# Reordering the compressed branch, the maxima and the turns in the sparse attention of a four-layer decoder trunk

### What is the reference?

```python
s_c = einsum('bgrqd,bgkd->bgrqk', qn, k_cmp) * scale      # 31 compressed keys
p_c = masked_softmax(s_c, cmp_end[None, :] <= t[:, None])
o_c = einsum('bgrqk,bgkd->bgrqd', p_c, v_cmp)
...
o_s = softmax over the selected blocks (with 8 blocks and n_sel = 8: all causal keys) @ v
o_w = softmax over the window of 512 keys @ v
return gc[..., 0:1] * o_c + gc[..., 1:2] * o_s + gc[..., 2:3] * o_w
```

### Which lines change?

Only the order of instructions changes. TensorE: at every 8th unit the turn of unit u comes right after the scores, ahead of the projection step; cmp_turn moves from v % 16 == 1 to v % 16 == 0; the value projection's turn (values_turn) from v = 19 to v = 17. ScalarE: the high part of the turned compressed probabilities comes one unit sooner, the high part of the turned values at w = 2 in place of 5 (w is u % 8). VectorE: unit_max(u+2) comes before unit_inverse(u+1); unit_lo(u-1) comes after item_dve, cmp_mask, cmp_difference and cmp_gate; cmp_scale moves from u % 16 == 0 to w == 7 before it; cmp_lo moves from u % 16 == 2, behind unit_lo, to u % 16 == 0, ahead of unit_lo.

```diff
--- before.py
+++ after.py
@@ -733,7 +733,7 @@
 
                         item_copy(g + 1, v // 8)
                     unit_hi(u, w % 4)
-                    if u % 16 == 1:
+                    if u % 16 == 0:
 
                         act.wait_ge(s_ct, u // 16 + 1)
                         nc.scalar.activation(pcs[0:2 * CS, u // 16 % 2, :], ps[0:2 * CS, BX, :], ACT.Copy).then_inc(s_cc, 1)
@@ -741,7 +741,7 @@
                         head_copy(u // 8 - 1, 4 * (u // 8), BO + (u // 8 - 1) % 2)
                     if w == 4 and u > 8:
                         head_hi(u // 8 - 1, oh)
-                    if turned and w == (5 if item[1] == 1 else 3):
+                    if turned and w == (2 if item[1] == 1 else 3):
                         item_hi(*item)
                     if u // 8 < NSA_ITEMS - 2 and w == 4:
                         c = 4 + 4 * (g + 1) + v // 8
@@ -1142,6 +1142,9 @@
                     u = 32 * g + v
                     if u + 2 < NSA_UNITS:
                         nsa_scores(u + 2)
+                    if v % 8 == 0:
+
+                        turn(u, v % 4)
                     if g < GROUPS - 1:
                         n = 4 * (g + 1) + v // 8
                         if v % 8 == 0:
@@ -1159,10 +1162,11 @@
                         cmp_scores(u // 16 + 1)
                     if u % 2 and u >= 3:
                         nsa_pv((u - 3) // 2)
-                    turn(u, v % 4)
-                    if v % 16 == 1:
+                    if v % 16 == 0:
                         cmp_turn(u // 16)
-                    if v == 19 and g < GROUPS - 1:
+                    if v % 8:
+                        turn(u, v % 4)
+                    if v == 17 and g < GROUPS - 1:
 
                         pe.wait_ge(s_cl, u // 16 + 1)
                         values_turn(g + 1)
@@ -1543,27 +1547,28 @@
                     turned = v < 8 or g < GROUPS - 1
                     j = u // 16 + 1
                     following = H % 2 == 1 and H + 1 < HEADS
+                    if u + 2 < NSA_UNITS:
+                        unit_max(u + 2, (u + 2) % 4)
+                    if w == 7 and following:
+                        cmp_inverse(j)
                     if u + 1 < NSA_UNITS:
                         unit_inverse(u + 1)
-                    if u + 2 < NSA_UNITS:
-                        unit_max(u + 2, (u + 2) % 4)
-                    if u:
-                        unit_lo(u - 1, (u - 1) % 4)
-                    if turned and w == (6 if item[1] == 1 else 2):
+                    if turned and w == (3 if item[1] == 1 else 2):
                         item_dve(*item)
                     if w == 4 and following:
                         cmp_mask(j)
                     if w == 5 and following:
                         cmp_difference(j)
+                    if w == 7 and following:
+                        cmp_gate(j)
+                    if u % 16 == 0:
+                        cmp_lo(u // 16)
+                    if u:
+                        unit_lo(u - 1, (u - 1) % 4)
                     if w == 6 and following:
                         cmp_sum(j)
                     if w == 7 and following:
-                        cmp_inverse(j)
-                        cmp_gate(j)
-                    if u % 16 == 0 and u:
-                        cmp_scale(u // 16)
-                    if u % 16 == 2:
-                        cmp_lo(u // 16)
+                        cmp_scale(j)
                     if w == 3 and u > 8:
                         head_add(H - 1, BO + (H - 1) % 2)
                     if w == 5 and u > 8:
```

### Where does the old version spend its time?

The page is one execution under the profiler, slowest core; times in us unless marked ns, Lnnn a source line. Parts: engine busy times, 40 slices in busy tenths (PEclk is TensorE's granted clock), DMA queues, the critical chain, the costliest instruction groups (busy, mean ns, idle before and its releaser), DMA issues.

```text
span 1414.0 us, 20012 instructions
## 1 busy us (share of the span) xinstructions
PE 1355.5 (96%) x7050; PEld 1116.4 (79%) x7050; DVE 700.9 (50%) x1312; ACT 671.1 (47%) x1249; POOL 618.3 (44%) x406
## 2 busy tenths in 40 slices
PE   8979999988999999999999999998999999999997
PEld 6867787867888888888888778877788888888886
DVE  3347777786554434340007578778374343432006
ACT  4347777776234444442213667777234444443110
POOL 2257777673345444444434222223235444444441
PEclk9989999999999999999999999999999999999999
DMA  9432222111333333333232221222423333334221
GB/s 286 100 75 53 45 60 61 54 38 48 124 96 106 97 96 91 102 100 129 99 89 92 69 75 47 66 72 75 149 60 105 104 93 100 89 104 134 91 74 59
DMA packets 170237, 127.59 MB, mean 90 GB/s; under 512 B 24032, under 2 KB 155860, under 8 KB 170164
## 3 DMA queue, kind: packets, MB, share of 16 engines
q1 hardware_dynamic: 170164, 126.63, 30.5%
HBM read 116.98 MB, written 4.39 MB: 86 GB/s over the span
## 4 chain that ended last, share of the span: by engine, by line
PE 78%; DVE 13%; issue 3%; ACT 3%; POOL 2%; DMA 1%; SPq 1%; DVEq 0%; POOLq 0%; ACTq 0%
PE ps L927 15%; PE ps L929 15%; PE ps L928 15%; PE ps L1185 7%; PE ps L1187 6%; PE ps L1184 6%; PE ps L1089 2%; DVE xt L1606 2%; PE ps L1103 2%; PE ps L1056 2%; DVE prob L1463 1%; DVE xt L1596 1%; DVE negmax L1450 1%; DVE stats L1600 1%; PE ps L1225 1%
## 5 line engine op out<-in xcount | busy, mean ns | idle before, releaser
L466 POOL TENSOR_TENSOR wl<-raw,wh 128x1024 fp32r<-128x1024 f32 x178 | 432.7, 2434 | 667.7 <-ACT wh L585 667.6
L927 PE MATMUL ps<-xh,wh 128*128 128x512 f32 x968 | 392.2, 405 | 1.6 <-ACT work L657 1.0
L929 PE MATMUL ps<-xh,wl 128*128 128x512 f32 x968 | 378.9, 391 | 0.0
L928 PE MATMUL ps<-xl,wh 128*128 128x512 f32 x968 | 378.0, 391 | 0.0
L585 ACT ACTIVATE wh<-raw 128x1024 fp32r<-128x1024 f32 x192 | 201.9, 1052 | 201.1 <-PE ps L1187 190.9
L929 PEld LDWEIGHTS ps<-xh,wl 128*128 128x128 f32 x968 | 182.2, 188 | 39.1
L927 PEld LDWEIGHTS ps<-xh,wh 128*128 128x128 f32 x968 | 184.1, 190 | 34.7 <-ACT work L657 1.4
L928 PEld LDWEIGHTS ps<-xl,wh 128*128 128x128 f32 x968 | 182.9, 189 | 32.1
L1627 DVE SCALAR_TENSOR_TENSOR work<-ps,conv,work 128x511 f32<-128x511 f32 x88 | 66.0, 750 | 221.2 <-ACT work L807 155.8
L1596 DVE SCALAR_TENSOR_TENSOR xt<-xt,ps 128x512 f32<-128x512 f32 x32 | 20.5, 682 | 242.7 <-PE ps L1187 242.4
L1185 PE MATMUL ps<-wl,gh 128*128 128x512 f32 x352 | 139.6, 396 | 0.0
(11 more groups left out here) (198 smaller groups left out, 2076.6 us busy)
## 6 DMA issues: line engine op xcount, KB each, us to landing
raw<-in_ffn_w_up SPq DMA_DIRECT2D x88, 512.0 KB, 3.8
raw<-in_ffn_w_down SPq DMA_DIRECT2D x44, 512.0 KB, 3.5
raw<-in_fox_w_in SPq DMA_DIRECT2D x24, 512.0 KB, 4.0
raw<-in_nsa_w_in SPq DMA_DIRECT2D x12, 512.0 KB, 5.5
xt<-in_x SPq DMA_DIRECT2D x8, 512.0 KB, 4.8
raw<-in_nsa_w_in SPq DMA_DIRECT2D x16, 256.0 KB, 3.9
raw<-in_nsa_w_o SPq DMA_DIRECT2D x8, 512.0 KB, 3.8
raw<-in_fox_w_o SPq DMA_DIRECT2D x8, 512.0 KB, 3.5
```

The costliest lines, as they stand in the source:

```text
L466: nc.gpsimd.tensor_tensor(wl[:, slot, :, :], raw[:, slot, :, :], wh[:, slot, :, :].bitcast(F32), ALU.subtract).then_inc(s_wl, 1)
L927: nc.tensor.matmul(o, ah, bh, start=start, stop=False)
L928: nc.tensor.matmul(o, ah, bl, start=False, stop=False)
L929: return nc.tensor.matmul(o, al, bh, start=False, stop=stop)
```

### What were the times without the change?

| | |
|---|---|
| Median of 3 runs | 1416.02 us (1415.75 to 1416.43) |
| Profiled execution | 1415.75 us, span 1414.0 us |
| PE busy | 1355.5 us (96%) |
| PEld busy | 1116.4 us (79%) |
| DVE busy | 700.9 us (50%) |
| ACT busy | 671.1 us (47%) |
| POOL busy | 618.3 us (44%) |
| Chain that ended last | PE 78%, DVE 13%, issue 3%, ACT 3%, POOL 2% |

### What was predicted before the run?

TensorE was taken to set the pace in groups 0 to 2, idling longer only in the last group. The terms 5.5 + 2 + 0.5 - 3.4 - 1.5 gave +3.1 us: 1419.0 us, between 1410.0 and 1424.0.

### Did it help?

Change in run time: +1.5%.

The changed kernel took 1435.84 us (1435.67 to 1437.13, four runs) against 1415.88 us for the kernel before, 19.96 us more. The ratio, 1.0147 with a 95% interval of 1.0135 to 1.0160, is worked out from more runs of the changed kernel than these four, and comes out a little above the quotient of the two medians. The kernel is slower by about 20 us. It is lost in the sparse attention: from the scores of unit 2 to those of unit 127 the profiled execution took 264.45 us, before 244.12 us.

The account below looks back on a forecast made before the run.

Parts of the forecast that it names:

- The wait in the last head group: Group 3, compressed branch at 2 places: TensorE stands a little more than 1.1 us at each, 2 us more.
- The mask and rotary steps ahead of a unit's low part: VectorE: the mask may add 0.5 us; the rotary product gives some 1.5 us where scores await a new group's queries.
- The earlier maximum: Last group: exponentials start sooner; a quarter of ScalarE's 13.6 us wait for the maximum reaches TensorE, 3.4 us gained.
- The wait in groups 0 to 2: Every 16th unit: VectorE chain of 2.54 us against 1.42 us of TensorE work; about 1.1 us at 5 places, 5.5 us.

### Why the direction was right and the size six times too small

The forecast was 3.1 us more, 1419.0 us, with 1424.0 as its upper end; measured were 20 us more, 1435.84 us. The steps that failed are four. The wait in the last head group was put at 2 us and cost 6.35. The mask and rotary steps ahead of a unit's low part were put at a gain of 1.0 us and cost 4.0. The earlier maximum was to give 3.4 us back and gave nothing that could be measured. And 3.9 us are left for which the sum had no term.

**The main cause.** VectorE works its instructions off in order, and the change put the low part of a unit, which TensorE's value products need one step later, behind the compressed low part, which waits for a turn on TensorE and a copy on ScalarE. With that one pair of VectorE instructions back in order and all else changed, the kernel took 1423.45 us instead of 1435.84: 12.4 of the 20 us. With the pair back only at the two places of the last head group it took 1429.49 us, so those two places cost 6.35 us and the five in the first three groups the other 6.0 us (each to about 2 us, by the intervals of the ratios).

**The wait in groups 0 to 2: the right mechanism, the right size in part by luck.** The prediction added up turn 0.60, copy 0.58, two low parts of 0.68 each, took off the 1.42 us in which TensorE has its own work, and came to 1.1 us at five places, 5.5 us. The trace shows waits of 1.13 to 1.29 us, 6.1 us in sum, and the runs 6.0 us. The mechanism is the predicted one, and TensorE, busy for 61.81 of 65 us there before, had little idle time that could absorb the wait. But in the changed kernel's trace both terms are larger. From the start of the compressed turn (164.32) to the value product (167.35) 3.03 us pass and not 2.54, as ScalarE's copy began only 0.95 us after the turn did, behind an exponential and a high part; in the kernel before it was 1.00 us (164.06 and 165.06), where the sum had the 0.60 us of the turn. And TensorE had 1.90 us of work meanwhile and not 1.42. The 1.42 us had been read at the turn's old place, where the scores that follow it are those of 128 keys; at its new place those of 512 keys follow. The two errors of 0.5 us cancel. The scores behind the compressed turn, before and changed:

```profile
164.41 0.42 PE L1056 MATMUL ps<-kw,qs 128*128 128x128 f32 x2
...
164.68 0.71 PE L1056 MATMUL ps<-ks,qs 128*128 128x512 f32 x2
```

**The wait in group 3: the first mis-sized term.** The prediction gave the two places there 2 us together; they cost 6.35 us. Two things were left out. First, the last group has no projection step beside the scores at that point, so the same VectorE chain leaves TensorE waiting 2.08 us and not 1.1: the projection step took 0.95 us at u = 32. The prediction knew that the group lacks these steps, but gave it about the same wait, with no sum of its own. Secondly, in these waits the granted clock fell to half, 0.50 over 6.8 us each time, after a stretch of 3.20 us in which TensorE had been busy for 1.20 us. What that costs shows where the same order of compressed steps was tried in the kernel before: its two places in group 3 have waits of the same kind, and where the clock fell the two steps took 6.36 us, where it didn't 5.16 us. That is 1.2 us for one fall of 3.4 us in that run. In the changed kernel each fall lasted twice as long. Its two blocks of steps in group 3 are 7.5 us longer in the trace than with the pair back there, and its waits for the unit low part in them account for some 4.3 us of that; about 3 us are left for the slower clock, an estimate. No run changed the clock alone. The page "TensorE: Matmul & The Clock Gate" of the Trainium skill, section "What's actually happening", names two states, 1.2 GHz when idle and 2.4 GHz when busy, set by how busy TensorE has been; the 0.50 and 1.00 of this trace agree with it.

**The gain from the earlier maximum: not there.** The prediction took 3.4 us off, a quarter of the 13.6 us that ScalarE waited for the maximum in the last group. The kernel before with that swap alone took 1415.83 us beside 1415.09, a ratio of 1.0005 (0.9996 to 1.0015), and the changed kernel with the swap undone took 1436.48 us, as long as with it. Putting the maximum first moved its wait, it didn't end it: in the last group VectorE now waited 10.6 us in place of 3.8 us for TensorE's scores ahead of the maximum, and ScalarE's wait for the maximum was 14.4 us. The swap's trace is 1.8 us shorter in groups 0 to 2 and 1.5 us longer in the last, where its clock fell once; whether the swap brings that fall was not tried. A share of another engine's waiting time was booked as a gain with no check of what the waited-for instruction itself waits for.

**The steps ahead of the low part: the second mis-sized term.** The prediction gave 0.5 us for the mask ahead of the low part and took off 1.5 us for a sooner rotary product. The second is borne out in the trace: three waits of 0.56 us for a new group's queries, 1.7 us in all, are gone in the changed kernel. The first was far too small. With the unit low part ahead of all these VectorE steps the kernel took 1419.46 us, 4.0 us less than with the compressed low part alone put back. So the steps ahead of the low part cost 4.0 us net where a net gain of 1.0 us had been forecast; without the rotary product's gain they would have cost more, as that run has its three waits again. The trace of the changed kernel shows the largest part of it: at each of seven places the turn of the unit waited 0.47 to 0.50 us, 3.4 us in all, for a low part held up by the compressed branch's gate product, which the prediction had not looked at.

**What stays open.** With every low part first the kernel is still 3.9 us (ratio 1.0031, 1.0019 to 1.0044) over before. The turn that is now ahead of the projection step, and so waits more often for GpSimd's scaling (24 waits, 11.8 us, against 14 and 8.7 us), is a candidate. A fall of the clock for some 7 us in group 3 is another: the two steps at its start hold 2.6 of the 3.5 us that this trace is longer. Neither was tried by itself, and so the cause of this part stays open. The four parts, 6.0, 6.35, 4.0 and 3.9 us, are differences between successive runs; that they sum up to the whole is no check on them.

### What carries over to other kernels?

When an instruction with a long chain of other engines before it is put ahead of one that is ready, on an engine that works in order, what it costs is the chain's time less what the consumer has to do meanwhile; work that out at each place where the loop has another mix of work, not once. Before a wait is booked as a gain, look at what the waited-for instruction waits for. Where TensorE is already idle a good deal, one more wait can go with a lower clock too, as both places of the last group showed here.

### What did the runs show of the hardware that was not expected?

A wait of TensorE of one to two us can go with a fall of its clock or not. In the changed kernel it fell within waits of 2.08 and 2.09 us; in the run with the compressed steps alone moved it stayed at full after a wait of 2.15 us at u = 96 and fell after one of 2.15 us at u = 112. Waits of 1.13 to 1.29 us in groups 0 to 2, with TensorE busy around them, left it at 1.00. But waits of 1.38 us (the maximum first, alone) and 1.39 us (every low part first) in the last group were each followed by a fall within 0.7 us, and one of 1.41 us near the end of the attention in the kernel before was not. The falls lasted 3.4 to 6.8 us. What decides it stays open.
